# Conformer layer norm sums moved in the order of work, normed tokens in two halves, two stores

### What is the reference?

```python
h = rmsnorm(x, norm_g)
p = einsum('btd,dn->btn', h, w_in)              # D_MODEL 1024 -> 16*512 + 8 + 4*1024 columns
(a_b, a_c, a_u, a_z, r_q, r_k, r_v, r_z, c_glu, c_z,
 m_q, m_k, m_v, m_o, m_z, m_i, m_f, g_all) = split(p)
o_a = silu(a_z) * (a_b * dwconv3(a_c * a_u))
rq, rk = rotary(r_q), rotary(r_k) * 128**-0.5
ret = retention_chunked(rq, rk, r_v, s_ret)     # 4 heads of 128, chunks of 128 tokens
o_r = silu(r_z) * head_norm(ret)
conv_c = dwconv31(glu_v * sigmoid(glu_g)) + conv_c_b
o_c = silu(c_z) * silu(layernorm(conv_c))       # mean and variance over 512 channels
hm = sigmoid(m_o) * mlstm_chunked(m_q, m_k, m_v, m_i, m_f, state)
o_m = silu(m_z) * head_norm(hm)
proj = einsum('btnw,nwd->btnd', stack([o_a, o_r, o_c, o_m]), w_br)
y = x + einsum('btd,de->bte', sum_n(sigmoid(g_n) * proj_n), w_out)
y = rmsnorm(y, final_g)
```

### What was edited?

Four parts. (1) In the queue of the convolution, the key rotation stays in the second place of the last head, but `add1` (GpSimd's addition of the four channel groups), `ln1`, `add2`, `ln2` and `ln3` come 10 to 13 places later. (2) `hf`, the normed own tokens, is written by two operations of 4 blocks each, queued after tiles 1 and 2 of the first head, where one operation of 8 blocks stood behind tile 2 and the unit after it; the units wait for each half by itself. (3) At the start `wi` (the gates' small weights) goes ahead of the two `scale` steps, and the drains `raw` 0 and 1 go behind tile 0. (4) The result is stored in two parts of 4 blocks and not in three of 4, 2 and 2.

```diff
--- before.py
+++ after.py
@@ -55,7 +55,7 @@
 PRODS = 4
 WARM = 17
 HALVES = (slice(0, KD // 2), slice(KD // 2, KD))
-Y_PARTS = (slice(0, 4), slice(4, 6), slice(6, 8))
+Y_PARTS = (slice(0, 4), slice(4, 8))
 BRANCHES = (0, 3, 2, 1)
 GATE_ORDER = [n * KD + j for n in BRANCHES for j in range(KD)]
 
@@ -137,7 +137,7 @@
 
     def attention(g):
 
-        a = [[("w",)]] if g == "m" else []
+        a = [[], [("w",)]] if g == "m" else []
         a += [[("at", g, x)] for x in ("kt", "vt", "kts", "vts", "sc", "scs")]
         b = [[]] + [[("at", g, x, i)] for i in (0, 2) for x in ("num", "nums")] + [[]]
         norms = [("pre", g, x) for x in (("den", "gate", "stat", "aggr") if g == "m" else ("stat", "aggr"))]
@@ -154,20 +154,26 @@
     def own_kv(p, i):
         unit(PAIRS[p][0] + "kv"[i], PAIRS[p][1], pair_items[p][i])
 
-    plan.extend([("hx",), ("xsq",), ("scale", 0), ("scale", 1), ("wi",)])
+    plan.extend([("hx",), ("xsq",), ("wi",), ("scale", 0), ("scale", 1)])
     pair_split(0)
     own_kv(0, 0)
     plan.extend([("xp", 0), ("rms",)])
     own_kv(0, 1)
-    plan.extend([("raw", 0), ("raw", 1), ("xp", 1)])
+    plan.append(("xp", 1))
     for p in range(len(PAIRS)):
         for j in range(PT):
             plan.append(("tile", p, j))
             if p != 1 or j > 1:
                 plan.append(("evac", p, j))
+            if (p, j) == (0, 0):
+                plan.extend([("raw", 0), ("raw", 1)])
+            if (p, j) == (0, 2):
+                plan.append(("h", 1))
             if p == 0:
                 if j + 2 < PT:
                     plan.append(("xp", j + 2))
+                if j == 1:
+                    plan.append(("h", 0))
                 if j:
                     plan.append(("sq", j - 1))
                 if j == PT - 1:
@@ -177,8 +183,6 @@
                 elif j < 3:
                     own_kv(1, j - 1)
                     plan.append(("raw", j + 1))
-                    if j == 2:
-                        plan.append(("h",))
                 elif j < PT - 1:
                     own_unit()
                 if j == 4:
@@ -201,8 +205,9 @@
                 if p == LAST_PAIR["m"]:
                     attn_q.extend(attention("m")[0])
                 elif p == len(PAIRS) - 1:
-                    conv_q.extend([[], [("turn", "k"), ("add1",)], [], [], [("ln1",)], [], [("add2",)], [], [("ln2",)], [], [], [("ln3",)],
-                                   [("xres",)]])
+                    conv_q.extend([[], [("turn", "k")]] + [[]] * 9)
+                    conv_q.extend([[("add1",)], [], [], [("ln1",)], [], [], [("add2",)], [], [], [], [("ln2",)], [], [],
+                                   [("ln3",)], [("xres",)]])
             if PAIRS[p][0] == "m" and j == 1:
                 plan.append(("ncol", p))
             if j == 2 and p + 1 < len(PAIRS):
@@ -300,7 +305,7 @@
              "norm": 1, "ln1": 1, "ln2": 1, "ln3": 1, "rtok": 1, "ysq": 1, "finish": 1}
 DVE_PARTS = {"turn": 1, "hx": 2, "wi": 1, "rms": 1, "h": 1, "xp": 1, "ift": 1, "g1": 2, "g2": 1, "g3": 1, "g4": 1, "g5": 1, "w": 1,
              "rtok": 1, "ext": 1, "pre": 1, "norm2": 1, "ln1": 1, "ln2": 1, "ln3": 1,
-             "a_out": 1, "ncol": 1, "vscale": 1, "finish": 3}
+             "a_out": 1, "ncol": 1, "vscale": 1, "finish": 2}
 
 
 def act_parts(step):
@@ -655,10 +660,9 @@
                     sp.wait_ge(hist_out, 32)
                     sp.dma_start(x_res[:, :, :], xown[:, :, own]).then_inc(xres_in, 16)
 
-            for i in (0, 2):
-                dve_did(sp, ("finish",), i + 1)
-                sp.dma_start(y[:, Y_PARTS[i]], yt[:, Y_PARTS[i]]).then_inc(y_out, 16)
-            sp.wait_ge(y_out, 48)
+            dve_did(sp, ("finish",))
+            sp.dma_start(y[:, Y_PARTS[0]], yt[:, Y_PARTS[0]]).then_inc(y_out, 16)
+            sp.wait_ge(y_out, 32)
 
         @block.gpsimd
         def _(pool):
@@ -777,8 +781,6 @@
                     once(("o", i[0]), dve_did, o_last[i[0]])
                 elif (kind, i) in RAW_OWN:
                     pass
-                elif kind != "out":
-                    once("hf", dve_did, ("h",))
                 for k in range(blocks):
                     if kind == "br":
                         x = o_src[i[0]][:, k]
@@ -790,6 +792,8 @@
                         if u == 0 and k in (0, KD // 2):
                             dve_did(pe, ("hx",), 2 if k else 1)
                             pe.wait_ge(*((w_in[slot], 16) if k else (first_half, 16)))
+                        elif (kind, i) not in RAW_OWN and k in (0, KD // 2):
+                            once(("hf", k), dve_did, ("h", int(k > 0)))
                         x = (hx if (kind, i) in RAW_OWN else hf)[:, k, TW - w:TW]
                     mm = pe.matmul(u_bank[u % BANKS][:, 0:w], w_raw[:, slot, sub * blocks + k], x, start=(k == 0),
                                    stop=(k == blocks - 1))
@@ -864,7 +868,7 @@
 
             def ifo(s):
                 x_free(s)
-                once("hf", dve_did, ("h",))
+                once(("hf", KD // 2), dve_did, ("h", 1))
                 for k in range(KD):
                     mm = pe.matmul(xb(s)[0:8, 0:N], wi_raw[:, k, :], hf[:, k, own], start=(k == 0), stop=(k == KD - 1))
                 mm.then_inc(x_pe, 1)
@@ -1022,7 +1026,7 @@
                 act.activation(p_hi[:, j], p_raw[:, j], ACT.Copy).then_inc(prior_high, 1)
                 if j == 5:
                     act.wait_ge(unit_done, len(RAW_OWN))
-                    dve_did(act, ("h",))
+                    dve_did(act, ("h", 1))
                 own_(act.activation(p_sq[:, j], p_raw[:, j], ACT.Square))
                 part()
 
@@ -1265,7 +1269,8 @@
                 TT(mats[UNITS[u][0]][:, UNITS[u][1]], u_bank[u][:, 0:N], rbc[:, own], ALU.mult).then_inc(unit_by_dve, 1)
 
             def h(s):
-                own_(TT(hf[:, :, :], hx[:, :, :], rbc[:, :].unsqueeze(1).to_broadcast([P, KD, TW]), ALU.mult))
+                ks = HALVES[s[1]]
+                own_(TT(hf[:, ks], hx[:, ks], rbc[:, :].unsqueeze(1).to_broadcast([P, KD // 2, TW]), ALU.mult))
                 part()
 
             def rtok_(s):
```

### What did one profiled run look like?

How to read it: one execution, slowest core, us unless ns; L and a number is a source line. 1 busy time by engine, 2 the same in 40 slices (tenths; PEclk the granted TensorE clock), 3 DMA queues, 4 the chain that set the end, 5 groups by cost and what they waited for, 6 DMA issues and landing times.

```text
span 445.7 us, 9040 instructions; the slowest of 8 cores (443.8 to 445.7 us)
## 1 busy us (share of the span) xinstructions
PE 430.1 (96%) x3681; PEld 424.2 (95%) x3681; DVE 190.6 (43%) x588; ACT 126.8 (28%) x304; POOL 77.5 (17%) x82
## 2 busy tenths in 40 slices
PE   7989999999999999999999999999599999999994
PEld 7989999999999999999999999999599999999994
DVE  4989345325831701514593263268630243111213
ACT  2854043222211311312621241213252131111132
POOL 0599600004030002003000300002000010111320
PEclk9999999999999999999999999999799999999998
DMA  7997532423652253344234313723027699899931
GB/s 213 324 328 268 158 83 96 144 93 107 143 183 101 96 171 114 107 136 139 94 96 152 133 49 100 229 99 94 3 51 242 206 257 328 262 301 284 300 136 49
DMA packets 22928, 72.05 MB, mean 162 GB/s; under 512 B 3784, under 2 KB 5320, under 8 KB 22888
## 3 DMA queue, kind: packets, MB, share of 16 engines
q1 hardware_dynamic: 22120, 70.13, 50.9%
q0 software_dynamic: 480, 1.19, 0.9%
q10 hardware_dynamic: 288, 0.17, 0.1%
HBM read 69.74 MB, written 1.73 MB: 160 GB/s over the span
## 4 chain that ended last, share of the span: by engine, by line
PE 86%; DVE 9%; DMA 2%; issue 1%; ACT 1%; DVEq 0%; SPq 0%; ACTq 0%
PE u_bank L794 47%; PE t_bank L809 10%; PE t_bank L815 10%; PE t_bank L812 10%; PE x_bank L849 7%; DMA x_own<-in_xown 2%; DVE p_lo L1254 1%; PE x_bank L942 1%; DVE k_st L1334 1%; DVE w_lo L1221 1%; DVE w_sc L1230 1%; DVE rope_tmp L1325 1%; DVE rt L1604 0%; PE x_bank L869 0%; DVE yt L1631 0%
## 5 line engine op out<-in xcount | busy, mean ns | idle before, releaser
L794 PE MATMUL u_bank<-hf,w_raw 128*128 128x132 f32 (+2 forms) x1472 | 181.3, 278 | 1.5 <-DVEq L1215 1.5
L794 PEld LDWEIGHTS u_bank<-hf,w_raw 128*128 128x128 f32 x1472 | 174.1, 189 | 2.7 <-issue 2.6
L812 PE MATMUL t_bank<-w_lo,p_hi 128*128 128x256 f32 x448 | 117.8, 281 | 0.0
L812 PEld LDWEIGHTS t_bank<-w_lo,p_hi 128*128 128x128 f32 x448 | 82.0, 191 | 0.0
L809 PE MATMUL t_bank<-w_hi,p_hi 128*128 128x256 f32 (+1 forms) x280 | 74.6, 295 | 0.0
L815 PE MATMUL t_bank<-w_hi,p_lo 128*128 128x256 f32 (+1 forms) x280 | 71.5, 284 | 0.0
L809 PEld LDWEIGHTS t_bank<-w_hi,p_hi 128*128 128x128 f32 x280 | 50.7, 192 | 0.3 <-issue 0.2
L815 PEld LDWEIGHTS t_bank<-w_hi,p_lo 128*128 128x128 f32 x280 | 50.6, 192 | 0.1
L678 POOL TENSOR_TENSOR w_sc<-w_raw,ng 128x1024 f32<-128x1024 f32 x14 | 27.7, 2009 | 123.3 <-PE t_bank L815 91.0
L809 PE MATMUL t_bank<-w_hi_packed,p_hi 128*128 128x256 f32 x168 | 48.7, 290 | 0.0
L815 PE MATMUL t_bank<-w_hi_packed,p_lo 128*128 128x256 f32 x168 | 46.8, 278 | 0.0
(11 more groups left out here) (299 smaller groups left out, 458.1 us busy)
## 6 DMA issues: line engine op xcount, KB each, us to landing
w_raw<-in_wa SPq DMA_DIRECT2D x63, 512.0 KB, 3.7
w_raw<-in_wg SPq DMA_DIRECT2D x32, 512.0 KB, 5.9
w_raw<-in_wb SPq DMA_DIRECT2D x16, 512.0 KB, 5.8
w_raw<-in_wo SPq DMA_DIRECT2D x8, 512.0 KB, 5.6
p_raw<-in_xp SPq DMA_DIRECT2D x7, 512.0 KB, 15.2
x_own<-in_xown SPq DMA_DIRECT2D x2, 326.0 KB, 5.8
x_res<-in_xown SPq DMA_DIRECT2D x1, 528.0 KB, 6.0
s_smp<-in_st SPq DMA_DIRECT2D x1, 516.0 KB
```

The source lines that it names most:

```text
L794: mm = pe.matmul(u_bank[u % BANKS][:, 0:w], w_raw[:, slot, sub * blocks + k], x, start=(k == 0), stop=(k == blocks - 1))
L812: pe.matmul(out[:, 0:2 * P], p_hi[:, j, k], lo[:, k], start=False, stop=False)
```

### How long did it take before?

| what | us |
|---|---|
| median of 3 runs | 452.72 |
| lowest, highest of them | 451.31, 515.51 |
| the profiled execution's own time | 447.51 |
| its span (core 6, the slowest; the others 443.8 to 444.5) | 445.7 |
| TensorE matmul busy | 430.1 (96%) |
| VectorE busy | 190.6 (43%) |
| ScalarE busy | 126.8 (28%) |
| GpSimd busy | 77.5 (17%) |

### What happened to the run time?

New time over old: 0.9743, so faster.

| | before | after |
|---|---|---|
| median, us | 452.19 | 439.56 |
| lowest to highest | 451.13 to 515.51 | 438.83 to 444.62 |
| the profiled execution's own time | 447.51 | 444.62 |
| its span (slowest core) | 445.7 (core 6) | 442.8 (core 0) |
| its other seven cores | 443.8 to 444.5 | 436.2 to 437.1 |

The ratio is 0.9743, 95% interval 0.9692 to 0.9794: faster by 2.6%.

What follows compares the result with a forecast made beforehand. The prediction took TensorE, busy 96% of the span, as the bound and summed 452.7 - 7.1 (last head) - 1.5 (start) + 0.3 (gates' weights) = 444.4 us, range 441.0 to 448.0.

Steps and rivals of the forecast that it cites:

- The norm sums: a wait of 4.65 us and 2.5 us of lower clock, 7.1 us in all: Last head: moving the second norm sum's matmul removes TensorE's 4.65 us idle and 2.5 us of low clock, 7.1 us.
- VectorE has the keys for the next tile in time: Last head, behind the back-transposes: VectorE, about 2 us ahead of before, has the next tile's keys in time.
- The sums run where VectorE is almost idle; at worst a new wait of 4 to 5 us opens among the gate units: Moved norm work: VectorE almost idle there; the counter-case, delayed bank releases, leaves some 449 us; gain within 2% given 0.56.
- The start: a wait of 1.5 us for the normed tokens goes, less 0.3 us for the gates' weights, 1.2 us in all: Start: the own units' 1.51 us wait for normed tokens goes; gates' weights taken earlier may give back 0.3 us.
- Two halves, queued one and two tiles earlier, are there in time: Start: normed tokens written as two halves instead of one 1.61 us operation arrive in time, saving 1.5 us.
- 452.7 us as the number to subtract from: Whole kernel: the time before the change, from which the forecast took its gains to reach 444.4 us.
- Two stores for three as nothing: End of the kernel: storing the result in two parts and not three was taken to change nothing.

### Why was the prediction wrong?

The prediction was 444.4 us, range 441.0 to 448.0, most likely within 2%. The kernel took 439.56 us for 452.19, ratio 0.9743. The direction was right and the range too high.

**The main cause of the outcome** is two-fold. The moved norm sums took away TensorE's wait of 4.65 us in the last head and the lower clock behind it on every core: with them alone the kernel took 444.7 us (ratio 0.985). And the normed tokens in two halves, queued earlier, nearly always took away a race between VectorE and GpSimd at 31 us, which made the slowest of the eight cores late: with the halves alone the kernel took 446.4 us (ratio 0.991), and with nothing but a wait that settles the race 447.7 us (ratio 0.993). At least one core was more than 2.5 us late in 27 of 33 executions of the kernel before. That the race is behind it in all of them is inferred: five late cores are in traces, and all five had lost it, while none of the 19 ordinary cores beside them had.

- *The norm sums: a wait of 4.65 us and 2.5 us of lower clock, 7.1 us in all.* Right in mechanism, and the size held. From the key rotation of the last head to the end, cores took 144.3 to 145.2 us before and 138.0 us after, 6.3 to 7.2 us less. It was worked out on core 6, one of those with the most to gain. How long the lower clock lasts behind the wait differs from core to core.
- *VectorE has the keys for the next tile in time.* Right. They are stored at 310.98 us, when TensorE is still in the back-transposes, and no wait follows.
- *The sums run where VectorE is almost idle; at worst a new wait of 4 to 5 us opens among the gate units.* It did not open: TensorE waits for nothing more from there to the last sum of squares.
- *The start: a wait of 1.5 us for the normed tokens goes, less 0.3 us for the gates' weights, 1.2 us in all.* **This is the step that failed: the term was sized at 1.2 us, and the changes at the start alone took 5.7 us off the time** (446.0 us, ratio 0.987). On an ordinary core 1.2 us is about right: the last head starts 1.0 us earlier. But the time is that of the slowest core, and the slowest core usually lost more there than the page of the profile showed. The profiled execution, at 447.5 us, was one of the few in which no core was late. When GpSimd's scaling of the next weights begins ahead of the operation on the normed tokens, that operation takes 2.8 to 3.2 us and not 1.6, TensorE waits 2.2 to 3.6 us and not 1.5, and then runs at the lower clock level, 1.2 GHz, for some 3 to 7 us; such a core ends 3 to 7 us later. With a wait that rules this order out, and the 1.5 us left in place, the time fell by 3.2 us. That is most of the 4.5 us by which this term was too small. The 0.3 us for the gates' weights was in no run by itself.
- *Two halves, queued one and two tiles earlier, are there in time.* In time, but by less than this says. The first half was written at 27.2 us, where the one operation stood at 30.6; the second began at 30.1, only 0.4 us earlier, and is in time because it is half as long. GpSimd's scaling still begins only 0.3 us behind its end (31.8 for 31.5 us on that core).
- *452.7 us as the number to subtract from.* The terms were measured in an execution of 447.5 us and taken off a median 5 us above it. That gap stood in the table of times, and the prediction gives no reason for it: it is mostly the same loss of the slowest core, as the six executions without a late core took 447.1 to 449.1 us.
- *Two stores for three as nothing.* Held: from VectorE's last reciprocal to the end of the span it is 5.1 us before (440.59 to 445.7) and 5.3 us after (431.60 to 436.9). A part of the change that was not counted, the weights step of the m heads one place later, takes away a wait of 0.46 us at 209.77 us. The trace shows that, and no run had it alone.

The Trainium skill has this in "SBUF — State Buffer", section "SBUF: two separate sides": the port pair that VectorE and GpSimd share is "an **exclusive lock**, not a bandwidth split", and a VectorE operation with two SBUF inputs takes part in it against a GpSimd operation that reads SBUF, as the scaling does. By that, one scaling in front of the normed tokens costs them its remaining length, and the traces agree: on two late cores of the kernel before, the first scaling ended at 32.44 and 32.99 us and the normed tokens 1.37 us later each time, and in the changed kernel the second half ended 0.68 us behind a scaling. The question could have been asked of the trace of the kernel before, where the operation on the normed tokens ended at 32.16 us and the scaling began 0.27 us later:

```profile
32.43 3.80 POOL L678 TENSOR_TENSOR w_sc<-w_raw,ng 128x1024 f32<-128x1024 f32 x2
```

Not settled: what makes GpSimd early on one core and not on the next. Six cores that lost the race are in traces. On three of them ScalarE waited 1.58, 2.14 and 2.20 us for the fourth chunk of earlier tokens, and on the ordinary ones of the same kernels at most 1.53 us; the three others converted the third chunk only at 20.2 to 20.8 us, ordinary ones at 18.2 to 19.7. Both fit a late transfer that puts GpSimd's additions and VectorE's operations into another order, but no run delayed a transfer on purpose. The halves do not rule the race out: one core in 48 of the changed kernel lost it and ended at 442.8 us for 437, and one in 80 with the halves alone ended at 449.7 us, of which there is no trace.

### What carries over to other kernels?

When a program runs on eight cores, ask for the spans of all of them in several executions before subtracting anything: a gap between the profiled execution and the median (here 447.5 and 452) is a term of its own, and it may be a race on the slowest core that the profiled execution happened to win. Where VectorE and GpSimd both work from SBUF, look at which of their operations starts first ahead of the one that TensorE waits for, and fix that order by a wait or by distance; here one wait was worth 0.7%. And a small product on TensorE that stands behind a late drain is cheap to move where nothing is short, and pays twice when the clock falls behind the wait, as it did here behind 4.65 us.

### What did the runs show of the hardware?

The same VectorE operation, 128 partitions x 1296 elements with two inputs, took 1.60 us ahead of a GpSimd operation and 3.18 us when the GpSimd operation had begun 0.08 us earlier; in the first case GpSimd's addition took 1.60 us for its usual 0.46. The normed tokens were written 1.37 us after the end of the scaling in front of them on two such cores of one execution, so the two operations ran one behind the other.

The length of one wait did not tell by itself whether TensorE's clock fell. With the halves alone, two cores of one execution waited for the same thing at 10 us:

```profile
10.21 1.17 PE L796 MATMUL u_bank<-hx,w_raw 128*128 128x132 f32 x8 [2.09 <-DVEq L1217]
...
11.00:13.00 2.00, 2.00 (x11) 2.00 (x10) 1.97 (x4) 1.26 (x2) 0.00 (x0) 0.57 1.00 362
```

is core 1, and

```profile
10.27 1.17 PE L796 MATMUL u_bank<-hx,w_raw 128*128 128x132 f32 x8 [2.23 <-DVEq L1217]
...
11.00:13.00 2.00, 2.00 (x17) 2.00 (x17) 1.97 (x4) 1.28 (x2) 0.00 (x0) 1.00 0.99 307
```

is core 2. The longer wait left the granted clock at 1.00, and behind the shorter it was 0.57 from 11 to 15 us. In the kernel before with the one wait added to GpSimd, 1.88 us at 32 us were followed by 0.50, the level of 1.2 GHz; in the kernel before itself, the 1.5 us at 32 us left it at 1.00 on every ordinary core.
